# Hybrid decoder layer on eight cores: the first modulation's vectors computed on TensorE in narrow fp32 tiles, two column tiles at a time

## The chip, the cores and the metric

One Trainium2 chip, all 8 cores. Every core runs the same program on its own block of 128 tokens of the 1024, and each one also projects the blocks before its own, as far as it needs their keys and values. The time is that of the slowest core, in microseconds of the device. Lower is better.

## The reference

```python
c_act = silu(c)                                     # (1, 1024)
ada = c_act @ w_ada + b_ada                         # (1, 6144)
shift1, scale1, gate1, shift2, scale2, gate2 = split(ada, 6)
h = rms_norm(x, norm1_g) * (1.0 + scale1) + shift1
proj = h @ w_in                                     # q, k, v of both head groups, gate
x = x + gate1 * (concat(window_attention(...), retention(...)) @ w_out)
h = rms_norm(x, norm2_g) * (1.0 + scale2) + shift2
x = x + gate2 * (square(relu(h @ w_mlp1)) @ w_mlp2)
```

Model width is 1024, the hidden width 4096, everything in fp32. The change touches how shift1 and scale1 are computed, 2 x 1024 sums of 1024 products each: 8 MB of `w_ada` are read for them.

## The kernel before

**Tiling.** P is 128 and KT is 8, the number of 128 wide tiles of the model width. Activations lie with the model width on the partitions, and a projection sums over the eight k tiles. Large products are made in three fp32r passes: each operand is split into a rounded part (`_hi`, a copy on ScalarE) and the rest (`_lo`, a subtraction on VectorE), and TensorE adds hi x hi, hi x lo and lo x hi (`passes`, L443, L445, L447). One such instruction streams 512 columns.

**Stages.** The stage of this case is the first: blocks 0 to 2 of the core (FIRST = 3) are projected together onto the retention's keys and values, 1024 columns of `w_in`, kept in SBUF as `wkv_hi` and `wkv_lo`. Step k of eight needs tile k of the weights (loaded to `wkv_f`, rounded by `kv_hi(k)` on ScalarE, subtracted by `kv_lo(k)` on VectorE) and tile k of the modulated activations of three blocks: `first_scaled(k)` on VectorE multiplies by 1/rms, `first_modulated(k)` on ScalarE applies `a1` and `shift1` of tile k (L835) and rounds (L837), `first_lo(k)` on VectorE subtracts (L1145). TensorE then does 18 matmuls. Behind this stage come the projections of the own block, five more blocks, attention, retention, the output projection and the MLP, whose weights stream through ring slots of 1 MB (`raw`). Four of them exist from the start, and four more open when all eight blocks are projected.

**shift1 and scale1 before.** `mod1_steps(k)` on VectorE (L1097, L1100) multiplies, for column tile k, the 8 row tiles of `w_ada` (128 x 256: 128 columns of shift1 and 128 of scale1) with the activated `ct`, one column of `ct` each, and adds them in two accumulators `acc_k`. `mod1_sum(k)` (L1105) adds the two. TensorE sums over the partitions and turns the result into a column with two matmuls against a vector of ones (`mod1_columns(k)`, L532). `mod1_column(k)` on VectorE (L1110 to L1113) adds biases and gain and so gives `scale1`, `shift1` and `a1` of one tile.

**Order.** Each engine has its own program order, written out by hand, and engines meet through counting semaphores. VectorE's order in a step is `kv_lo(k-1)`, `mod1_steps(k+1)`, `first_lo(k-1)`, `first_scaled(k+1)`, `mod1_column(k)`, `mod1_sum(k+1)`. The squares of the later blocks (`square`, L844, on ScalarE and `add_squares`, L1127, on VectorE) are put between the steps. Ahead of the steps stand the sums of squares of the three blocks: `ht_sq` on ScalarE, two reductions on VectorE, two matmuls against ones (L521), root on ScalarE (L894) and reciprocal on VectorE (L1197).

**Loads.** All large loads are issued by SyncE's queue (SP) in one fixed order: constants, the three blocks (`x_first`, four parts), then mod1 units and `wkv` tiles in turn. Each mod1 unit is 1 MB in two transfers with runs of 512 bytes. A load waits until its ring slot was read: a slot that a mod1 unit held, until VectorE's products of it are done. GpSimd's queue loads one table of constants (0.65 MB), zeroes an accumulator once the sums of squares are there (L431) and loads the gate bias.

Of the kernel before, what the change touches and what calls it, by code (L numbers as in the profile page):

```python
# [23 lines left out]
P = 128  # L24
D = 1024
# [72 lines left out]
MOD1_STEPS = KT + 1  # L98
# [22 lines left out]
def hybrid_layer(nc, x, xt_first, xt_later, c, norm1_g, norm2_g, w_ada, b_ada, w_in, q_norm_g, k_norm_g, sinks,  # L121
                 ret_norm_g, w_out, w_mlp1, w_mlp2, consts, out):
    ctx = ExitStack()
    with ctx:
# [57 lines left out]
        acc_k = at("acc_k", [2, 2, 2 * P], ACC0)  # L182
# [91 lines left out]
        s_acck, s_col1, s_colr, s_mod1 = sem("mod1_acc"), sem("mod1_columns"), sem("mod1_columns_read"), sem("mod1_ready")  # L274
# [63 lines left out]
        def _(sp):  # L338
# [12 lines left out]
            def load(u):  # L351
# [15 lines left out]
                dst, done = raw[RAW_SLOT[n]], s_raw[RAW_SLOT[n]]  # L367
                whole = dst[:, :, :].rearrange("p a b -> p (a b)")
                if name == "mod1":
                    for j in range(2):  # L370
                        sp.dma_start(whole.rearrange("p (r j n) -> p r j n", r=KT, j=2)[:, :, j, :],
                                     w_ada_k[:, :, j * D + i * P:j * D + (i + 1) * P]).then_inc(done, 16)
# [66 lines left out]
        def _(pe):  # L439
# [77 lines left out]

            pe.wait_ge(s_ones, 1)
# [4 lines left out]

            def mod1_columns(k):

                pe.wait_ge(s_acck, MOD1_STEPS * (k + 1))
                if k >= 2:
                    pe.wait_ge(s_colr, k - 1)
                if k == 1:
                    pe.wait_ge(s_vec, 1)  # L530
                for j in range(2):
                    mm = pe.matmul(ps[:, k % 2, j:j + 1], acc_k[:, k % 2, 0, cols(j)], one[:, 0:1], start=True, stop=True)  # L532
                mm.then_inc(s_col1, 1)

            pe.wait_ge(s_vrow, 16 * 7)
            pe.wait_ge(s_ct, 1)
            pe.transpose(ps[:, B_SMALL, 64:64 + V_ROWS], vrow[0:V_ROWS, :], cst[0:V_ROWS, C_ID:C_ID + V_ROWS]).then_inc(s_vt, 1)
            mod1_columns(0)
            pe.wait_ge(s_rms, 1)
            for k in range(KT):  # L540
                pe.wait_ge(s_flo, k + 1)
                pe.wait_ge(s_kvlo, k + 1)
                for s in range(FIRST):
# [3 lines left out]
                    if s == 0 and k == 0:  # L547
                        mod1_columns(1)
                    if s == (2 if k == 0 else 0) and k + 2 < KT:
                        mod1_columns(k + 2)  # L550
                    if s == 1 and k == KT - 1:
                        pe.wait_ge(s_colr, KT)
# [255 lines left out]
        def _(act):  # L808
# [21 lines left out]
            def first_modulated(k):  # L830

                act.wait_ge(s_fsv, k + 1)
                act.wait_ge(s_mod1, k + 1)
# [55 lines left out]
            for j in range(X_PARTS):  # L889
                act.wait_ge(s_xf[j], 16)  # L890
                act.activation(ht_sq[:, x_part(j), :, :].rearrange("p a b c -> p (a b c)"),
                               ht_f[:, x_part(j), :, :].rearrange("p a b c -> p (a b c)"), ACT.Square).then_inc(s_sq, 1)
            act.wait_ge(s_ss, 1)
            act.activation(rms_f[:, :, :].rearrange("p a b -> p (a b)"), ps[:, B_TURN, 0:FIRST * P], ACT.Sqrt, bias=eps[:, :], scale=1.0 / D).then_inc(s_rms, 1)  # L894
            act.wait_ge(s_vt, 2)
            act.activation(vec[:, :], ps[:, B_SMALL, 64:64 + V_ROWS], ACT.Copy).then_inc(s_vec, 1)
# [178 lines left out]
        def _(dve):  # L1075
# [12 lines left out]
            def mod1_steps(k):  # L1088

                wait_raw(dve, ("mod1", k))  # L1090
                if k >= 2:
                    dve.wait_ge(s_col1, k - 1)
                rows = raw[RAW_SLOT[UNIT["mod1", k]]][:, :, :].rearrange("p a (r n) -> p (a r) n", r=KT // 2)
                for r in range(KT):
                    acc = acc_k[:, k % 2, r % 2, :]
                    if r < 2:
                        dve.tensor_scalar(acc, rows[:, r, :], ct[:, r:r + 1], None, ALU.mult).then_inc(s_acck, 1)  # L1097
                    else:
                        dve.wait_ge(s_acck, MOD1_STEPS * k + r - 1)
                        dve.scalar_tensor_tensor(out=acc, in0=rows[:, r, :], scalar=ct[:, r:r + 1], in1=acc, op0=ALU.mult, op1=ALU.add).then_inc(s_acck, 1)  # L1100

            def mod1_sum(k):

                dve.wait_ge(s_acck, MOD1_STEPS * k + KT)
                dve.tensor_tensor(acc_k[:, k % 2, 0, :], acc_k[:, k % 2, 0, :], acc_k[:, k % 2, 1, :], ALU.add).then_inc(s_acck, 1)  # L1105

            def mod1_column(k):

                dve.wait_ge(s_col1, k + 1)
                link(dve.scalar_tensor_tensor(out=scale1[:, k:k + 1], in0=ps[:, k % 2, 1:2], scalar=1.0, in1=vec[:, V_SCALE1 + k:V_SCALE1 + k + 1],  # L1110
                                              op0=ALU.add, op1=ALU.add))
# [371 lines left out]
```

## Time and profile before

| | us |
|---|---|
| median of 3 runs | 335.94 |
| the runs | 335.94, 336.0, 333.13 |
| the profiled execution | 339.22 |
| its span on the slowest core (core 6) | 337.4 |
| spans of all cores | 326.2 to 337.4 |
| TensorE matmul busy | 278.5 (83%) |
| VectorE busy | 256.4 (76%) |
| ScalarE busy | 178.7 (53%) |
| bytes moved | 81.00 MB, mean 240 GB/s |

The trace follows one execution. Times in it count from the first instruction of the slowest core, and the span ends with that core's last instruction. PE is TensorE, PEld its weight loads, DVE VectorE, ACT ScalarE, SPq SyncE's queue of DMA issues. An fp32 matmul appears as two instructions, an fp32r one as one. A matmul's recorded length contains the way through the array, so that neighbouring ones overlap; how many fit in a stretch is read from their starts.

### The profile page before, as it was taken

The numbers are of one execution on the slowest core, as the hardware profiler recorded it, in microseconds if no ns is written. First come the engines' busy times: TensorE is split into PE (matmuls) and PEld (weight loads), VectorE is DVE, ScalarE is ACT, GpSimd is POOL, SyncE is SP. The second block draws the span as 40 slices with busy tenths as digits, with TensorE's granted clock in tenths as the row PEclk, the third lists the DMA queues.
The fourth block names the chain that finished last, engine by engine and source line by source line (L and its number), as shares of the span: only waits on it lengthen the run. The fifth ranks groups of instructions, "written<-read, shape, count | busy, mean of one in ns | idle before, by whom it ended". The sixth has DMA issues, their size and how long they took to land.

```text
span 337.4 us, 4196 instructions; the slowest of 8 cores (326.2 to 337.4 us)
## 1 busy us (share of the span) xinstructions
PE 278.5 (83%) x1218; PEld 225.3 (67%) x1218; DVE 256.4 (76%) x340; ACT 178.7 (53%) x270; POOL 4.2 (1%) x9
## 2 busy tenths in 40 slices
PE   0130868789999799599999479989999999999995
PEld 0010757578787577368688367778888888888883
DVE  0688599994989974986888577954879679788783
ACT  1441225374939229637560076585758559468550
POOL 1030000000000000000000000000000000000000
PEclk9999999999999899969999968866888888888887
DMA  4999999991399765199199999983899999999101
GB/s 86 291 259 269 280 263 258 289 323 83 124 286 305 283 162 212 41 342 297 54 200 321 231 321 295 361 301 137 234 310 322 314 340 299 324 327 333 66 0 62
DMA packets 41773, 81.00 MB, mean 240 GB/s; under 512 B 1872, under 2 KB 19480, under 8 KB 40728
## 3 DMA queue, kind: packets, MB, share of 16 engines
q1 hardware_dynamic: 41408, 80.03, 77.2%
q0 software_dynamic: 240, 0.68, 1.1%
q8 instruction: 10, 0.16, 0.2%
q14 instruction: 11, 0.09, 0.1%
q10 hardware_dynamic: 104, 0.03, 0.0%
HBM read 80.22 MB, written 0.52 MB: 239 GB/s over the span
## 4 chain that ended last, share of the span: by engine, by line
PE 42%; DVE 21%; DMA 10%; issue 10%; ACT 10%; SPq 4%; DVEq 1%; ACTq 0%
PE ps L443 13%; PE ps L445 13%; PE ps L447 13%; DMA raw<-in_w_ada 7%; ACT ht_f L865 4%; DMA raw<-in_w_out 3%; DVE lo L1086 3%; DVE acc L1172 3%; DVE acc_k L1100 2%; ACT hi L824 2%; DVE wkv_lo L1139 2%; DVE acc L1184 2%; SPq L402 1%; PE ps L767 1%; ACT ht_hi L869 1%
## 5 line engine op out<-in xcount | busy, mean ns | idle before, releaser
L1086 DVE TENSOR_TENSOR lo<-raw,hi 128x1024 fp32r<-128x1024 f32 x86 | 100.9, 1221 | 11.8 <-ACT hi L824 11.7
L824 ACT ACTIVATE hi<-raw 128x1024 fp32r<-128x1024 f32 x86 | 85.4, 1051 | 19.3 <-DMA raw<-in_w_out 18.2
L443 PE MATMUL ps<-wkv_hi,ht_hi 128*128 128x512 f32 x128 | 43.4, 421 | 20.7 <-DVE ht_lo L1145 20.7
L445 PE MATMUL ps<-wkv_lo,ht_hi 128*128 128x512 f32 x128 | 40.8, 401 | 0.0
L443 PEld LDWEIGHTS ps<-wkv_hi,ht_hi 128*128 128x128 f32 x128 | 22.8, 196 | 26.5 <-issue 23.4
L447 PE MATMUL ps<-wkv_hi,ht_lo 128*128 128x512 f32 x128 | 40.2, 396 | 0.0
L443 PE MATMUL ps<-hi,h_hi 128*128 128x512 f32 x64 | 29.3, 458 | 1.3 <-DVE h_lo L1410 1.3
L445 PEld LDWEIGHTS ps<-wkv_lo,ht_hi 128*128 128x128 f32 x128 | 24.9, 194 | 5.6
L445 PE MATMUL ps<-lo,h_hi 128*128 128x512 f32 x64 | 28.3, 443 | 0.0
L447 PEld LDWEIGHTS ps<-wkv_hi,ht_lo 128*128 128x128 f32 x128 | 24.6, 192 | 5.6
L447 PE MATMUL ps<-hi,h_lo 128*128 128x512 f32 x64 | 28.3, 442 | 0.0
L443 PE MATMUL ps<-hi,hidt_hi 128*128 128x512 f32 x64 | 23.0, 435 | 0.0
L447 PE MATMUL ps<-hi,hidt_lo 128*128 128x512 f32 x64 | 22.9, 433 | 0.0
L445 PE MATMUL ps<-lo,hidt_hi 128*128 128x512 f32 x64 | 22.9, 433 | 0.0
L1184 DVE SCALAR_TENSOR_TENSOR acc<-raw,ct,acc 128x2048 f32<-128x2048 f32 x8 | 18.8, 2350 | 2.6 <-DMA raw<-in_w_ada 2.4
L835 ACT ACTIVATE ht_f<-ht_f,shift,a 128x384 f32<-128x384 f32 x8 | 5.7, 708 | 26.9 <-DVE a L1113 26.9
L1100 DVE SCALAR_TENSOR_TENSOR acc_k<-raw,ct,acc_k 128x256 f32<-128x256 f32 x48 | 19.7, 483 | 0.0
L865 ACT ACTIVATE ht_f<-stg,shift,a 128x128 f32<-128x128 f32 x40 | 16.4, 484 | 3.7 <-DVE stg L1134 3.7
L443 PE MATMUL ps<-hi,ht_hi 128*128 128x512 f32 x24 | 11.2, 468 | 8.1 <-DVE lo L1086 8.0
L443 PEld LDWEIGHTS ps<-hi,h_hi 128*128 128x128 f32 x64 | 14.4, 225 | 4.2 <-issue 1.6
L1056 ACT ACTIVATE hidt_hi<-ps 128x512 fp32r<-128x512 f32 x8 | 4.8, 599 | 23.2 <-PE ps L767 23.2
L1172 DVE SCALAR_TENSOR_TENSOR acc<-raw,ct,acc 128x2048 f32<-128x2048 f32 x7 | 16.4, 2348 | 0.5 <-DMA raw<-in_w_ada 0.5
(180 smaller groups left out, 439.3 us busy)
## 6 DMA issues: line engine op xcount, KB each, us to landing
raw<-in_w_mlp SPq DMA_DIRECT2D x32, 1024.0 KB, 13.8
raw<-in_w_ada SPq DMA_DIRECT2D x32, 512.0 KB, 9.5
raw<-in_w_ada SPq DMA_DIRECT2D x8, 1024.0 KB, 10.8
raw<-in_w_in SPq DMA_DIRECT2D x7, 1024.0 KB, 11.6
wkv_f<-in_w_in SPq DMA_DIRECT2D x8, 512.0 KB, 8.6
stg<-x_later SPq DMA_DIRECT2D x5, 512.0 KB, 8.3
raw<-in_w_out SPq DMA_DIRECT2D x4, 512.0 KB, 10.9
raw<-in_w_out SPq DMA_DIRECT2D x2, 1024.0 KB, 12.2
```

What stands on the lines that cost most here:

```text
L443: pe.matmul(b, thi, w, start=first, stop=False)
L445: pe.matmul(b, thi, w, start=False, stop=False)
L447: mm = pe.matmul(b, tlo, w, start=False, stop=last)
L824: act.activation(hi_half(n), raw_half(n), ACT.Copy).then_inc(s_whi, 1)
L835: act.activation(f, f, ACT.Identity, bias=shift1[:, k:k + 1], scale=a1[:, k:k + 1]).then_inc(s_ft, 1)
L865: h = act.activation(ht_f[:, k, slot, :], stg[:, s % 2, k, :], ACT.Identity, bias=shift1[:, k:k + 1], scale=a1[:, k:k + 1])
L1056: act.activation(hidt_hi[:, b % 2, :, :].rearrange("p a b -> p (a b)"), ps[:, HIDT_BANKS[b % 2], :], ACT.Copy).then_inc(s_hthi, 1)
L1086: dve.tensor_tensor(lo_half(n), raw_half(n), hi_half(n).bitcast(F32), ALU.subtract).then_inc(s_wlo, 1)
L1100: dve.scalar_tensor_tensor(out=acc, in0=rows[:, r, :], scalar=ct[:, r:r + 1], in1=acc, op0=ALU.mult, op1=ALU.add).then_inc(s_acck, 1)
L1139: dve.tensor_tensor(wkv_lo[:, k, :], wkv_f[:, k, :], wkv_hi[:, k, :].bitcast(F32), ALU.subtract).then_inc(s_kvlo, 1)
L1172: dve.scalar_tensor_tensor(out=acc0[:, :], in0=row, scalar=ct[:, r:r + 1], in1=acc0[:, :], op0=ALU.mult, op1=ALU.add).then_inc(s_acc0, 1)
L1184: dve.scalar_tensor_tensor(out=acc1[:, :], in0=row, scalar=ct[:, r:r + 1], in1=acc1[:, :], op0=ALU.mult, op1=ALU.add).then_inc(s_acc1, 1)
```

## The change

A unit of `w_ada` is cut in another way: instead of all 8 row tiles of one column tile it holds 4 row tiles of two column tiles (GROUP = 2), so that two units (UNITS = 2) make a group of two column tiles, and there are four groups. It is 1 MB as before, with runs of 1 KB. TensorE does the products: the stationary operand is one column of `ct` repeated 32 times (`c_wide`), and a matmul gives 32 equal rows of sums at the partitions `top` to `top + 32` of one PSUM bank. Shift and scale, even and odd row tiles go to four such strips. ScalarE copies the bank's 256 columns to `mrow`, and TensorE turns them to columns with one matmul per column tile against `pick`, a 128 x 2 matrix that has a one at partitions 0 and 64 (first column) and at 32 and 96 (second column): this adds the halves. VectorE then makes `scale1`, `shift1` and `a1` of two tiles at once (`mod1_group`). `mod1_steps`, `mod1_sum` and `mod1_column` go.

The orders change with it. On TensorE units 0 and 1 and columns(0) stand ahead of the sums of squares, unit 2 behind them, and unit k + 2 ahead of step k for k = 1 to 5; columns of the next group stand in the odd steps. In SP's order the unit 1 of `w_ada` comes ahead of `wkv` tile 0, and the later blocks' tokens come behind k = 4 and 6 instead of 2 and 4.

```diff
-MOD1_STEPS = KT + 1
+GROUP = 2
+GROUPS = KT // GROUP
+UNITS = KT // GROUPS
+MOD_W = 32
+def unit_rows(u):
+    i = u % UNITS
+    return range(i * KT // UNITS, (i + 1) * KT // UNITS)
...
                     if user == "mod1":
-                        sp.wait_ge(s_acck, MOD1_STEPS * j + KT)
+                        sp.wait_ge(s_unit, j + 1)
...
             load(("mod1", 0))
+            load(("mod1", 1))
             for k in range(KT):
                 sp.dma_start(wkv_f[:, k, :], w_in_k[:, k, COL_RKV:COL_RKV + D]).then_inc(s_wkv[k], 16)
-                for ahead in ((1, 2) if k == 0 else (k + 2,)):
-                    if ahead < KT:
-                        load(("mod1", ahead))
-                if k in (2, 4):
-                    load_x(3 + k // 4)
+                if k + 2 < KT:
+                    load(("mod1", k + 2))
+                if k in (4, 6):
+                    load_x(k // 2 + 1)
...
+            def mod1_unit(u):
+                g, rows = u // UNITS, unit_rows(u)
+                slot = RAW_SLOT[UNIT["mod1", u]]
+                pe.wait_ge(s_raw[slot], LOADED[UNIT["mod1", u]])
+                if u % UNITS == 0 and g:
+                    pe.wait_ge(s_mrow, g)
+                w = raw[slot][:, :, :].rearrange("p a b -> p (a b)").rearrange("p (r j n) -> p r j n", r=len(rows), j=2)
+                for i, r in enumerate(rows):
+                    for j in range(2):
+                        top = MOD_W * (2 * (r % 2) + j)
+                        mm = pe.matmul(ps[top:top + MOD_W, B_STATE, 0:GROUP * P], c_wide[:, r, :], w[:, i, j, :], start=(r < 2),
+                                       stop=(r >= KT - 2), skip_group_check=True)
+                mm.then_inc(s_unit, 1)
+            def mod1_columns(g):
+                pe.wait_ge(s_mrow, g + 1)
+                if g:
+                    pe.wait_ge(s_colr, g)
+                else:
+                    pe.wait_ge(s_vec, 1)
+                for i in range(GROUP):
+                    mm = pe.matmul(ps[:, B_SMALL, 2 * i:2 * i + 2], mrow[:, g % 2, cols(i)], pick[:, :], start=True, stop=True)
+                mm.then_inc(s_col1, 1)
...
+            pe.wait_ge(s_wide, 1)
+            mod1_unit(0)
+            mod1_unit(1)
+            mod1_columns(0)
             pe.wait_ge(s_ones, 1)
             for j in range(2):
                 pe.wait_ge(s_ssk, j + 1)
                 mm = pe.matmul(ps[:, B_TURN, 0:FIRST * P], one[:, :], ssf[:, j, :, :].rearrange("p a b -> p (a b)"), start=(j == 0), stop=(j == 1))
             mm.then_inc(s_ss, 1)
-            mod1_columns(0)
+            mod1_unit(2)
             pe.wait_ge(s_rms, 1)
             for k in range(KT):
+                if k >= 1 and k + 2 < KT:
+                    mod1_unit(k + 2)
                 pe.wait_ge(s_flo, k + 1)
                 pe.wait_ge(s_kvlo, k + 1)
...
-                    if s == 0 and k == 0:
-                        mod1_columns(1)
-                    if s == (2 if k == 0 else 0) and k + 2 < KT:
-                        mod1_columns(k + 2)
+                    if s == 0 and k % GROUP == 1 and k + 1 < KT:
+                        mod1_columns((k + 1) // GROUP)
...
+            act.wait_ge(s_unit, UNITS)
+            act.activation(mrow[:, 0, :], ps[:, B_STATE, 0:GROUP * P], ACT.Copy).then_inc(s_mrow, 1)
             act.wait_ge(s_ss, 1)
...
             for k in range(KT):
                 kv_hi(k)
                 first_modulated(k)
-                if k in (4, 6):
-                    square(3 + k // 6)
+                if k % GROUP == 1 and k + 1 < KT:
+                    mod1_rows((k + 1) // GROUP)
+                if k in (5, 7):
+                    square(3 + k // 7)
...
+            for g in range(GROUPS):
+                kv_lo(GROUP * g)
+                mod1_group(g)
+                for k in range(GROUP * (g + 1), min(GROUP * (g + 2), KT)):
+                    first_scaled(k)
+                first_lo(GROUP * g)
+                kv_lo(GROUP * g + 1)
+                first_lo(GROUP * g + 1)
+                if g >= GROUPS - 2:
+                    add_squares(g + 1)
```

## Rows read from the trace of the kernel before

**Rows 1.** Busy time by stretch: us, engines (x instructions), TensorE clock granted, DMA share, GB/s
```profile
34.80:81.90 47.10, 39.77 (x175) 32.04 (x176) 38.35 (x91) 19.32 (x26) 0.00 (x0) 1.00 0.89 262
...
226.00:333.00 107.00, 106.58 (x416) 88.75 (x416) 80.84 (x80) 67.79 (x82) 0.00 (x0) 0.80 0.75 241
```

**Rows 2.** Waits from 20 to 82 us: in total, times, longest
```profile
ACT ht_f L835 <- DVE a L1113: 26.9, 7, 7.4
...
PE ps L443 <- DVE ht_lo L1145: 20.7, 6, 13.4
```

**Rows 3.** Timeline of one step, VectorE and ScalarE: start, us, engine, line, operation
```profile
44.78 0.71 ACT L835 ACTIVATE ht_f<-ht_f,shift,a 128x384 f32<-128x384 f32 x1 [3.44 <-DVE a L1113]
...
44.94 1.22 DVE L1139 TENSOR_TENSOR wkv_lo<-wkv_f,wkv_hi 128x1024 fp32r<-128x1024 f32 x1
...
45.58 0.53 ACT L837 ACTIVATE ht_hi<-ht_f 128x384 fp32r<-128x384 f32 x1
...
46.01 1.04 ACT L828 ACTIVATE wkv_hi<-wkv_f 128x1024 fp32r<-128x1024 f32 x1
46.07 0.61 DVE L1097 TENSOR_SCALAR acc_k<-raw,ct 128x256 f32<-128x256 f32 x2
...
46.60 2.46 DVE L1100 SCALAR_TENSOR_TENSOR acc_k<-raw,ct,acc_k 128x256 f32<-128x256 f32 x6
...
48.97 0.56 DVE L1145 TENSOR_TENSOR ht_lo<-ht_f,ht_hi 128x384 fp32r<-128x384 f32 x1
...
49.91 0.15 DVE L1110 SCALAR_TENSOR_TENSOR scale<-ps,vec 128x1 f32<-128x1 f32 x1
...
50.65 1.22 DVE L1139 TENSOR_TENSOR wkv_lo<-wkv_f,wkv_hi 128x1024 fp32r<-128x1024 f32 x1
```

**Rows 4.** Timeline of TensorE in the stage: its start, the columns, steps 6 and 7
```profile
34.82 1.19 PE L443 MATMUL ps<-wkv_hi,ht_hi 128*128 128x512 f32 x2 [13.35 <-DVE ht_lo L1145]
...
39.91 0.63 PE L447 MATMUL ps<-wkv_hi,ht_lo 128*128 128x512 f32 x2
...
45.53 0.50 PE L532 MATMUL ps<-one,acc_k 128*128 128x1 f32 x4
...
72.12 0.62 PE L443 MATMUL ps<-wkv_hi,ht_hi 128*128 128x512 f32 x2
...
80.28 0.38 PE L459 MATMUL ps<-ssk,one 128*128 128x128 f32 x2
...
81.88 0.28 PE L562 MATMUL ps<-hi,ht_hi 128*128 128x256 f32 x1
```

**Rows 5.** Timeline of the sums of squares, the root and the reciprocal
```profile
17.06 1.62 PE L521 MATMUL ps<-ssf,one 128*128 128x384 f32 x2 [1.05 <-DVE ssf L1191]
...
18.76 1.28 ACT L894 ACT_TABLE_LOAD   x1 [5.02 <-PE ps L521]
...
20.73 2.55 DVE L1197 RECIPROCAL rinv_f<-rms_f 128x384 f32<-128x384 f32 x1 [0.40 <-ACT rms_f L894]
```

**Rows 6.** Timeline of the attention's fp32 matmuls: 64 row tiles, then 64 column tiles
```profile
120.52 1.13 PE L590 MATMUL ps<-kt,qt 64*128 64x256 f32 x8 [0.63 <-DVE kt L1269]
...
137.62 1.09 PE L606 MATMUL ps<-prt,kv 128*64 128x256 f32 x8
```

**Rows 7.** Two stretches by engine as in rows 1, and the second unit's first use
```profile
5.40:13.00 7.60, 0.00 (x0) 0.00 (x0) 1.55 (x1) 3.54 (x6) 0.00 (x0) 1.00 0.86 278
13.00:18.00 5.00, 2.56 (x4) 1.17 (x5) 5.00 (x6) 0.74 (x1) 0.54 (x1) 1.00 0.96 239
...
26.07 0.61 DVE L1097 TENSOR_SCALAR acc_k<-raw,ct 128x256 f32<-128x256 f32 x2 [1.73 <-DMA raw<-in_w_ada]
```

**Rows 8.** Timeline: the last unit's issue, a later block's squares, the last weight tile's landing
```profile
51.05 2.00 SPq L371 DMA_DIRECT2D raw<-in_w_ada  x2
...
62.08 1.98 DVE L1127 TENSOR_REDUCE ssk<-sqj 128x128 f32<-128x1024 f32 x1
...
64.45 1.06 ACT L828 ACTIVATE wkv_hi<-wkv_f 128x1024 fp32r<-128x1024 f32 x1 [1.20 <-DMA wkv_f<-in_w_in]
```

More of the change, by code:

```diff
@@ L181, in hybrid_layer @@
         ACC0 = room(8)
-        acc_k = at("acc_k", [2, 2, 2 * P], ACC0)
+        mrow = at("mrow", [2, GROUP * P], ACC0)
+        c_wide = at("c_wide", [KT, MOD_W], ACC0 + 2 * KB)
+        pick = at("pick", [2], ACC0 + 4 * KB)
         acc0 = at("acc0", [2 * D], ACC0)
@@ L369, in load @@
                 if name == "mod1":
+                    g, rows = i // UNITS, unit_rows(i)
                     for j in range(2):
-                        sp.dma_start(whole.rearrange("p (r j n) -> p r j n", r=KT, j=2)[:, :, j, :],
-                                     w_ada_k[:, :, j * D + i * P:j * D + (i + 1) * P]).then_inc(done, 16)
+                        first = j * D + g * GROUP * P
+                        sp.dma_start(whole.rearrange("p (r j n) -> p r j n", r=len(rows), j=2)[:, :, j, :],
+                                     w_ada_k[:, rows[0]:rows[-1] + 1, first:first + GROUP * P]).then_inc(done, 16)
                 elif name == "mod2":
@@ L522, in _ @@
             mm.then_inc(s_ss, 1)
[L524 to L537, printed above, removed]
-            mod1_columns(0)
+            mod1_unit(2)
             pe.wait_ge(s_rms, 1)
             for k in range(KT):
+                if k >= 1 and k + 2 < KT:
+                    mod1_unit(k + 2)
                 pe.wait_ge(s_flo, k + 1)
@@ L1086, in weight_lo @@
                 dve.tensor_tensor(lo_half(n), raw_half(n), hi_half(n).bitcast(F32), ALU.subtract).then_inc(s_wlo, 1)
[L1088 to L1111, printed above, removed]
-                dve.tensor_tensor(shift1[:, k:k + 1], ps[:, k % 2, 0:1], vec[:, V_SHIFT1 + k:V_SHIFT1 + k + 1], ALU.add).then_inc(s_colr, 1)
-                dve.tensor_tensor(a1[:, k:k + 1], scale1[:, k:k + 1], vec[:, V_N1 + k:V_N1 + k + 1], ALU.mult).then_inc(s_mod1, 1)
+            def mod1_group(g):
+                dve.wait_ge(s_col1, g + 1)
+                tiles = slice(GROUP * g, GROUP * (g + 1))
+                turned = ps[:, B_SMALL, 0:2 * GROUP].rearrange("p (k j) -> p j k", j=2)
+                link(dve.scalar_tensor_tensor(out=scale1[:, tiles], in0=turned[:, 1, :], scalar=1.0,
+                                              in1=vec[:, V_SCALE1 + GROUP * g:V_SCALE1 + GROUP * (g + 1)], op0=ALU.add, op1=ALU.add))
+                dve.tensor_tensor(shift1[:, tiles], turned[:, 0, :], vec[:, V_SHIFT1 + GROUP * g:V_SHIFT1 + GROUP * (g + 1)],
+                                  ALU.add).then_inc(s_colr, 1)
+                dve.tensor_tensor(a1[:, tiles], scale1[:, tiles], vec[:, V_N1 + GROUP * g:V_N1 + GROUP * (g + 1)],
+                                  ALU.mult).then_inc(s_mod1, 1)
@@ L1188, in _ @@
             dve.memset(one[:, :], 1.0).then_inc(s_ones, 1)
+            dve.wait_ge(s_cid, 32)
+            dve.tensor_tensor(pick[:, :], ident[:, 0:64:32], ident[:, 64:128:32], ALU.add)
+            dve.wait_ge(s_ct, 1)
+            dve.tensor_copy(c_wide[:, :, :], ct[:, :].unsqueeze(2).broadcast_to([P, KT, MOD_W])).then_inc(s_wide, 1)
             for j in range(2):
@@ L1192, in _ @@
                                   ht_sq[:, cols(j, KT // 2), :, :].rearrange("p k s t -> p (s t) k"), AX_X, ALU.add).then_inc(s_ssk, 1)
-            dve.wait_ge(s_ct, 1)
-            mod1_steps(0)
-            mod1_sum(0)
             dve.wait_ge(s_rms, 1)
             dve.reciprocal(rinv_f[:, :, :].rearrange("p a b -> p (a b)"), rms_f[:, :, :].rearrange("p a b -> p (a b)")).then_inc(s_rinv, 1)
+            dve.wait_ge(s_vec, 1)
             dve.wait_ge(s_rinv, 1)
             first_scaled(0)
-            dve.wait_ge(s_vec, 1)
-            mod1_column(0)
-            mod1_steps(1)
-            mod1_sum(1)
             first_scaled(1)
-            for k in range(1, KT):
-                kv_lo(k - 1)
-                if k + 1 < KT:
-                    mod1_steps(k + 1)
-                first_lo(k - 1)
-                if k + 1 < KT:
-                    first_scaled(k + 1)
-                mod1_column(k)
-                if k + 1 < KT:
-                    mod1_sum(k + 1)
-                if k in (5, 7):
-                    add_squares(3 + k // 7)
-            kv_lo(7)
-            first_lo(7)
+            for g in range(GROUPS):
[8 more added lines that the diff above has]
+                    add_squares(g + 1)
             weight_lo(0)
```

21 lines of the change are left out of this document (15 added, 6 removed).

## The prediction

> **What bounds the kernel now.** I cut the span into stages first. Only one stage holds an instruction that the diff touches: from the first projection matmul at 34.82 us to the last one of the eight k steps, behind which the next matmul stands at 81.88 us [rows 4]. In that stage VectorE is busy 38.35 of 47.10 us, TensorE 39.77, the DMA engines 0.89 of the time [rows 1], so three resources are near their limit and the waits have to decide. They say that TensorE waited 20.7 us for `ht_lo` and ScalarE 26.9 us for `a` [rows 2]: both come from VectorE. One step of VectorE shows why. From the start of one `wkv_lo` to the next, 44.94 to 50.65, are 5.71 us without a hole: `wkv_lo` 1.22, the eight products into `acc_k` (0.61 and 2.46, with overlap 3.0), `ht_lo` and the scaling 0.56 each, the three column operations and the sum of the accumulators [rows 3]. TensorE needs less for a step: 36 matmuls take from 72.12 to 80.28, 8.16 us, that is 0.227 each and 4.1 us for the 18 of a step [rows 4]. So VectorE bounds the middle of the stage, with about 1.1 us a step of TensorE waiting. The last steps of the stage, those 36 matmuls, have no hole: VectorE is ahead of TensorE there. Behind the stage all loads, conversions and matmuls follow each other through semaphores counted from this stage's end, and the last 107 us are TensorE's (106.58 busy [rows 1]). A shift of the stage's end therefore moves the end of the program by the same amount; I count it in full.
>
> **Removed.** VectorE loses the products, the sum and half of the column operations, 3.0 + 0.4 + 0.25 us a step: what remains is 1.22 + 0.56 + 0.56 and half of a 0.5 us column group, some 2.5 us a step. VectorE stops being the bound. ScalarE has per step 1.04 for `wkv_hi`, 0.71 and 0.53 for modulating [rows 3], and gets a copy of 128x256 each second step, which I put at 0.45, a little under the 0.53 of the 384 wide one: 2.5 us too. TensorE becomes the bound of most steps, and the question is how much work it gets and when it starts.
>
> **Added on TensorE: a unit.** A unit is 4 rows of tiles by 2 halves, 8 fp32 matmuls of 256 columns. The nearest rows are the two attention groups that also stream 256 fp32 columns: one fp32 matmul is two instructions there, eight instructions in two 64 row tiles go from 120.52 to their last end in 1.13 us, and eight in two 64 wide column tiles in 1.09 us, of which 0.38 is the length of the last one [rows 6]. So starts are 0.10 us apart, where the array streams 256 columns twice, 0.21 us at the upper of its two levels (2.4 GHz, against 1.2): two tiles run side by side, in rounds of about 0.21. A unit has 16 instructions on four tiles. Four abreast make 4 rounds, 0.85 us, and with about 0.1 to go into and 0.15 to come out of the narrow tiles 1.1 us. At the rate of rows 6, two abreast, it is 16 x 0.10 + 0.2 = 1.8 us. One after the other it is 16 x 0.21 = 3.4 us. I take 1.1, because in the second of rows 6 the program writes all four instructions of one tile ahead of the other's, and they still ran side by side: instructions go to a free tile, whichever stands first; the ends of the range are 0.9 and 1.8. Units 3 to 7 stand ahead of steps 1 to 5, on TensorE's path: 5 x 1.1 = 5.5 us. Units 0 to 2 run before the first step.
> The Trainium skill (TensorE: Matmul & The Clock Gate, "Part 3: Packing small matmuls") speaks against four abreast: a weight load overlaps running matmuls only in another row group, and matmuls start in program order. By the second half of it the two passes of one tile follow each other and only the second overlaps the next tile, 1.8 us a unit and 3.5 us more in the sum; that is a rival below. Rows 6 do not bear the rule out for two tiles.
>
> **The column matmuls** come four times instead of eight, at about 0.35 us in the warm stream (four instructions busy 0.50 [rows 4], the last overlapped): 3 x 0.35 within the steps.
>
> **The start.** Here the change moves three things onto one chain. Unit 1 has its data only when the second 1 MB of `w_ada` has landed, and TensorE's sums of squares now stand behind unit 0, unit 1 and columns(0). Landing: the bytes up to it are x_first 1.57 MB, two units 2.10 and constants some 0.6, 4.3 MB; delivered are 2.1 MB from 5.4 to 13 us and 1.2 to 18 us [rows 7], and with 0.27 MB/us behind that 4.3 MB are there at 21.7. In the kernel before this unit came behind one more 512 KB transfer and landed at 26.07 [rows 7], 1.8 us later than such a count gives; against that, runs of 1 KB in place of 512 B should help: the stretch with x_first, in runs of 1.5 KB, moves 278 GB/s at a share of 0.86, the one with `w_ada` 239 at 0.96. I take 21.7, with 20.5 and 23.5 as ends. From there, in order: unit 1 at the lower level, 4 x 0.43 + 0.2 = 1.9; copy with its semaphores 0.5; columns(0) 0.9; sums of squares 2.9 (the second pair alone is 1.62 [rows 5]); table load and root, from 18.76 to the reciprocal at 20.73, 1.95; reciprocal 2.55; two scalings 1.05; `wkv_lo`(0) 1.2; column group 0.5; modulate and round 1.3; `ht_lo` 0.6. The sum is 15.4, so the first projection matmul is at **37.1** instead of 34.8. Before, squares, root and reciprocal (to 23.3) lay beside the wait for that same load and cost nothing; that cover is gone, since all of it now follows the load. This takes back 2.3 us.
>
> **The steps.** Step 0 starts at the lower of TensorE's levels, after an idle stretch, as before: a pair of matmuls takes 1.19 us at 34.82 and 0.63 at 39.91 [rows 4]. Ten at 0.43 and eight at 0.227 are 6.1. Odd steps are 4.1 + 0.35, even ones 4.1. Is the data of an even step there? From the end of its group's second unit: copy 0.55, `wkv_hi` 1.05, `wkv_lo` 1.25, column group 0.5, modulate 1.35, `ht_lo` 0.6 = 5.3 us, against 4.45 + 1.1 = 5.55 on TensorE: just hidden. For step 6 it isn't: `square`(3) now stands on ScalarE ahead of `wkv_hi`(6), 1.05, and `add_squares`(3), 1.98 [rows 8], on VectorE ahead of `wkv_lo`(6), in sum 7.35 after unit 7 against 4.45, a hole of 2.9. Together: 6.1 + 3 x 4.45 + 2 x 4.1 + 2.9 + 2 x 4.1 + 0.1 = 38.85, plus the units 5.5. The stage ends at 37.1 + 38.85 + 5.5 = **81.45**, against 81.88.
>
> **Queues.** The bytes are unchanged. SP waits for units now instead of accumulators. Unit 3 is done at about 44, and the load of mod1 7, which needs its slot, was issued at 51.05 before. The later blocks' tokens are loaded two steps later in SP's order, and squared one step later, which the hole above contains. At the old rate the last `wkv` lands at 64.45 [rows 8], and mod1 7 by the same count of bytes at 59; step 7 needs the one at 71 and unit 7 the other at 65, so the load queue isn't on the path behind the start. POOL's zeroing and bias loads wait for the sums of squares, 9 us later than before; their first user is gate row 0, behind the stage. Widening c and `pick` are two small operations on VectorE, which has nothing else to do until the first squares are there.
> The Trainium skill (TensorEngine Tiling (Array Packing), "Key Properties") says that a change of tiling mode drains TensorE. I have 0.25 us a unit for that, 1.25 in the sum, from the edges of rows 6; without a drain the sum is 80.2, and with one of 0.5 us it is 82.7.
>
> **The sum** is 0.4 us less than the profiled execution's 339.22 us, of which 337.4 are its span, so 338.8. The median of the runs is 335.94, 3.3 lower; in its terms 335.5.
>
> **Rivals.**
> Earlier start and faster units. The second load lands at 20.5, units cost 0.9, and the hole of step 6 is half hidden: 1.2 + 1.0 + 1.4 more, 3.6, 331.9; with TensorE's upper level already on at step 0, another 1.6, 330.3. For it: VectorE's 20 us are gone, and the transfers have longer runs. Against it: seven microseconds of idle TensorE stand ahead of step 0.
> Slower: tiles not four abreast. At 1.8 a unit the sum is 339.0, at 3.4 it is 347.0. The point from which it is over 1% slower is 1.9 a unit. For it: no row shows more than two abreast, and the rule quoted above. Against: the pairs in rows 6. A late second load, 23.5, adds 1.8 to either.
> The change doesn't relieve anything since the stage waits for data. At a DMA share of 0.89 that is near, but the landings above leave 5 us; if transfers run 15% slower than before, the second load lands 2.5 us later and the last `wkv` at 73, 2 us behind its need in a step that has 2 us to spare: 338.0.
>
> **Numbers.** About 1% (3.4 us) is what a measurement of this kernel can tell from no change. Forecast 0.5, starved for data 0.08 (both within 1%); early start 0.24, of which 0.02 stays within 1%; tiles not abreast 0.18, all of it counted as slower together with its late loads. So faster 0.22, same 0.60, slower 0.18. The range takes in the early start, 331, and two abreast with half of the late load, 340.
>
> **What would show it.** A unit's matmuls: 16 instructions in 1.1 us warm. First projection matmul near 37, behind a chain load, unit 1, copy, sums of squares, root, reciprocal. TensorE's wait for `ht_lo` in the stage down from 20.7 to some 3 us beyond the start, in one piece ahead of step 6. The stage's end near 81.5. I am wrong if units take over 1.9 us, if the first matmul comes before 35, or if TensorE's waits stay spread over all steps.

## The result: slower by 1.4%, and the profile after

The changed kernel takes 339.87 us in the median of 4 runs (337.95 to 340.48) against 335.01 of the kernel before: a ratio of 1.014, 95% interval 1.007 to 1.021. Measured a second time beside two other kernels it came out at 1.016 (1.012 to 1.019). The forecast was 0.4 us less, a ratio of 0.999, so the sign and the size were wrong: the kernel lost 4.8 us. 339.87 us lies at the upper end of the range of 331 to 340, and that is luck: the end stood for units two abreast with half of a late load, and the units ran four abreast. The profiled execution took 340.48 us, its slowest core (core 1) has a span of 338.9. (Some executions of any of these kernels are slower, with a lower granted clock on some cores: the ratios below are of the fast ones alone, the times in us are medians of all, and two profiled executions hold such cores, at 0.88 to 0.90, namely six of the eight in that of the kernel before, and four in that of the hole filled with 20 matmuls, of which only the other four are used.)

The time by stretch first, with the columns of [rows 1]: the start, the stage and, further on, the last 107 us.

```profile
5.40:39.60 34.20, 9.85 (x58) 4.21 (x58) 12.33 (x13) 9.95 (x15) 3.32 (x4) 0.94 1.00 304
39.60:86.45 46.85, 43.96 (x238) 32.45 (x239) 21.01 (x31) 19.97 (x30) 0.00 (x0) 0.93 0.62 199
...
229.00:336.00 107.00, 96.49 (x416) 77.95 (x414) 81.05 (x81) 67.60 (x80) 0.00 (x0) 0.95 0.77 243
```

VectorE's busy time in the stage fell from 38.35 to 21.01 us, and the stage is as long as before, 46.85 against 47.10 us. But it starts at 39.59 and not at 34.82, and ends at 86.45 and not at 81.88 [rows 4]. The waits of 30 to 76 us (in total, times, longest) say where TensorE stands still:

```profile
PE ps L457 <- DVE ht_lo L1173: 7.7, 1, 7.7
...
DVE ssk L1155 <- ACT sqj L876: 5.1, 1, 5.1
```

Before, the waits for `ht_lo` were 20.7 us [rows 2], of which 13.35 stood ahead of step 0 [rows 4] and 7.3 in five of the steps. Now there are two: 7.7 us ahead of step 0 and, beyond this window, 2.74 ahead of step 6.

The start chain in the timeline of the changed kernel:

```profile
23.54 1.93 PE L543 MATMUL ps<-raw,c_wide 128*32 128x256 f32 x16 [5.17 <-DMA raw<-in_w_ada]
...
25.59 0.38 ACT L928 ACTIVATE mrow<-ps 128x256 f32<-128x256 f32 x1 [13.51 <-PE ps L543]
...
26.23 0.98 PE L555 MATMUL ps<-pick,mrow 128*128 128x2 f32 x4 [0.76 <-ACT mrow L928]
...
27.07 2.91 PE L568 MATMUL ps<-ssf,one 128*128 128x384 f32 x4
...
30.06 1.28 ACT L930 ACT_TABLE_LOAD   x1 [4.09 <-PE ps L568]
...
32.04 2.55 DVE L1226 RECIPROCAL rinv_f<-rms_f 128x384 f32<-128x384 f32 x1 [17.23 <-ACT rms_f L930]
...
37.36 0.71 ACT L867 ACTIVATE ht_f<-ht_f,shift,a 128x384 f32<-128x384 f32 x1 [4.48 <-DVE a L1140]
...
39.59 1.19 PE L457 MATMUL ps<-wkv_hi,ht_hi 128*128 128x512 f32 x2 [7.74 <-DVE ht_lo L1173]
```

Unit 1 waits 5.17 us for its load, and from its start at 23.54 everything is in series: the sums of squares at 27.07, ready since the reductions ended at 14.8, the root, the reciprocal. VectorE idles 17.23 us ahead of the reciprocal, which before ran at 20.73 beside the wait for the second load [rows 5].

The steps, and the hole ahead of step 6:

```profile
45.25 1.07 PE L543 MATMUL ps<-raw,c_wide 128*32 128x256 f32 x16
...
46.25 0.74 PE L457 MATMUL ps<-wkv_hi,ht_hi 128*128 128x512 f32 x2
...
69.27 1.05 ACT L876 ACTIVATE sqj<-stg 128x1024 f32<-128x1024 f32 x1
...
70.49 2.00 DVE L1155 TENSOR_REDUCE ssk<-sqj 128x128 f32<-128x1024 f32 x1 [5.14 <-ACT sqj L876]
...
72.42 1.21 DVE L1167 TENSOR_TENSOR wkv_lo<-wkv_f,wkv_hi 128x1024 fp32r<-128x1024 f32 x1
...
76.36 0.91 PE L457 MATMUL ps<-wkv_hi,ht_hi 128*128 128x512 f32 x2 [2.74 <-DVE ht_lo L1173]
...
78.78 1.05 PE L457 MATMUL ps<-wkv_hi,ht_hi 128*128 128x512 f32 x2
...
80.31 0.62 PE L461 MATMUL ps<-wkv_hi,ht_lo 128*128 128x512 f32 x2
```

A unit is 16 instructions in 1.07 us from first start to last end. The hole is 2.74 us, made by the squares as forecast. What follows was not forecast: the pairs of step 6 take 1.05 us, TensorE's lower level (1.2 GHz), until about 80, and only then 0.62. From the hole to the stage's end are 10.1 us here. But not every core fell. On core 6 of the same execution the hole is as long and the upper level stays:

```profile
77.21 0.70 PE L457 MATMUL ps<-wkv_hi,ht_hi 128*128 128x512 f32 x2 [2.74 <-DVE ht_lo L1173]
```

Five of the eight cores fell and took 10.1 us for the two last steps, three stayed and took 8.5. The kernel before has such a hole too, on every core, ahead of step 5, where `add_squares` stands there [rows 8] (2.78 to 2.82 us, and 3.98 on core 3, which waited for a load besides); core 6, from which the forecast was made, was one of three that stayed at the upper level:

```profile
68.83 0.70 PE L443 MATMUL ps<-wkv_hi,ht_hi 128*128 128x512 f32 x2 [2.80 <-DVE ht_lo L1145]
```

### The profile page after: what moved, and what is told of

It is laid out like the page before. It is cut to its first block, busy times and chain, and to the rows that moved or that the text cites. A ratio compares the mean times of both kernels' runs of the same rounds, so it can differ in the third digit from the quotient of the medians.

```text
span 338.9 us, 4276 instructions; the slowest of 8 cores (328.3 to 338.9 us)
## 1 busy us (share of the span) xinstructions
PE 273.1 (81%) x1330; PEld 213.0 (63%) x1330; DVE 229.8 (68%) x258; ACT 180.0 (53%) x274; POOL 4.2 (1%) x9
## 4 chain that ended last, share of the span: by engine, by line
PE 32%; DMA 24%; DVE 19%; ACT 12%; issue 9%; SPq 2%; DVEq 0%; ACTq 0%
DMA raw<-in_w_mlp 13%; PE ps L457 10%; PE ps L459 9%; PE ps L461 9%; DMA raw<-in_w_ada 9%; ACT ht_f L897 4%; DVE lo L1129 3%; DMA raw<-in_w_out 3%; DVE acc L1212 3%; ACT hi L856 3%; DVE acc L1200 3%; PE ps L543 2%; ACT ht_hi L901 1%; DVE rinv L1160 1%; ACT pr L992 1%
## 5 line engine op out<-in xcount | busy, mean ns | idle before, releaser
L856 ACT ACTIVATE hi<-raw 128x1024 fp32r<-128x1024 f32 x86 | 85.9, 1053 | 37.6 <-DMA raw<-in_w_mlp 17.7
L457 PE MATMUL ps<-wkv_hi,ht_hi 128*128 128x512 f32 x128 | 43.7, 423 | 10.6 <-DVE ht_lo L1173 10.5
L457 PE MATMUL ps<-hi,h_hi 128*128 128x512 f32 x64 | 26.6, 415 | 7.3 <-DVE lo L1129 5.3
L461 PE MATMUL ps<-hi,h_lo 128*128 128x512 f32 x64 | 25.9, 405 | 0.0
L459 PE MATMUL ps<-lo,h_hi 128*128 128x512 f32 x64 | 25.9, 404 | 0.0
L457 PE MATMUL ps<-hi,hidt_hi 128*128 128x512 f32 x64 | 21.3, 406 | 4.1 <-DVE hidt_lo L1440 4.1
L459 PE MATMUL ps<-lo,hidt_hi 128*128 128x512 f32 x64 | 21.0, 400 | 0.0
L461 PE MATMUL ps<-hi,hidt_lo 128*128 128x512 f32 x64 | 21.0, 400 | 0.0
L543 PE MATMUL ps<-raw,c_wide 128*32 128x256 f32 x128 | 11.2, 478 | 10.9 <-DMA raw<-in_w_ada 10.9
L457 PEld LDWEIGHTS ps<-hi,h_hi 128*128 128x128 f32 x64 | 12.7, 198 | 10.7 <-issue 8.4
L1167 DVE TENSOR_TENSOR wkv_lo<-wkv_f,wkv_hi 128x1024 fp32r<-128x1024 f32 x8 | 9.8, 1223 | 13.3 <-ACT wkv_hi L860 13.3
L457 PEld LDWEIGHTS ps<-hi,hidt_hi 128*128 128x128 f32 x64 | 12.2, 195 | 7.6 <-issue 5.3
```

Source lines behind the costliest of these rows:

```text
L457: pe.matmul(b, thi, w, start=first, stop=False)
L459: pe.matmul(b, thi, w, start=False, stop=False)
L461: mm = pe.matmul(b, tlo, w, start=False, stop=last)
L543: mm = pe.matmul(ps[top:top + MOD_W, B_STATE, 0:GROUP * P], c_wide[:, r, :], w[:, i, j, :], start=(r < 2), stop=(r >= KT - 2), skip_group_ ...
L856: act.activation(hi_half(n), raw_half(n), ACT.Copy).then_inc(s_whi, 1)
L1167: dve.tensor_tensor(wkv_lo[:, k, :], wkv_f[:, k, :], wkv_hi[:, k, :].bitcast(F32), ALU.subtract).then_inc(s_kvlo, 1)
```

## The experiments

The ratio is always to the kernel before, run on the same chip. "First" is the start of the first projection matmul, "end" that of the first matmul behind the stage, each the median over the eight cores of one profiled execution (over four of them for the hole filled with 20).

| kernel | first | end | ratio (95%) |
|---|---|---|---|
| before | 33.0 | 82.1 | 1 |
| changed | 39.5 | 86.6 | 1.014 (1.007 to 1.021) |
| changed, again | 39.7 | 87.1 | 1.016 (1.012 to 1.019) |
| sums of squares first | 31.6 | 79.0 | 0.990 (0.986 to 0.994) |
| later squares one step earlier | 39.8 | 83.7 | 1.006 (1.003 to 1.010) |
| both | 31.3 | 75.6 | 0.983 (0.979 to 0.988) |
| both, column groups first | 30.9 | 75.7 | 0.986 (0.979 to 0.993) |
| the same, constants later | 28.8 | 73.9 | 0.976 (0.971 to 0.981) |
| hole filled, 24 matmuls | 40.0 | 85.7 | 1.017 (1.012 to 1.022) |
| hole filled, 20 matmuls | 40.3 | 85.9 | 1.013 (1.009 to 1.017) |
| filled ahead of step 0 | 39.7 | 86.8 | 1.019 (1.014 to 1.024) |
| before, constants later | 32.9 | 81.4 | 1.002 (0.998 to 1.005) |

**Theories.** Against each other stood: the start chain costs most; the hole and the clock behind it cost most; the stage is bound by its data, or the units are too slow, and neither move helps.

**1. The sums of squares ahead of the units**, on TensorE and, with the root, on ScalarE.

```diff
-            pe.wait_ge(s_wide, 1)
-            mod1_unit(0)
-            mod1_unit(1)
-            mod1_columns(0)
             pe.wait_ge(s_ones, 1)
             for j in range(2):
...
             mm.then_inc(s_ss, 1)
+            pe.wait_ge(s_wide, 1)
+            mod1_unit(0)
+            mod1_unit(1)
+            mod1_columns(0)
             mod1_unit(2)
```

> The changed kernel with one move: TensorE's two sums of squares stand ahead of units 0 and 1 again, and ScalarE's root ahead of the copy of the first group. Theory 1 (the start chain: squares, root, reciprocal behind the second load): the sums of squares are ready at 14.8, so root and reciprocal end near 19.6, beside the load. From unit 1's end at 25.5: copy 0.5, columns 0.9, wkv_hi 1.05 and wkv_lo 1.2, column group 0.5, modulate 1.3, ht_lo 0.6. First projection matmul at 31 instead of 39.6, stage end at 78 instead of 86.5, time 8.6 below the changed kernel's 339.9: about 331, 1% below the kernel before. Theory 2 (the stage is bound by its data or by the unit matmuls, the start only waits for what comes anyway): first matmul earlier, but TensorE waits for loads in the steps and the end of the stage moves by under 3 us, time 337 or more.

Measured 333.18 us, ratio 0.990; first matmul at 31.6, end at 79.0. That is 8.0 us below the changed kernel by the ratios (0.024 x 335), 8.6 were expected. The timeline shows the cover restored: the reciprocal runs ahead of unit 1.

```profile
19.69 2.55 DVE L1226 RECIPROCAL rinv_f<-rms_f 128x384 f32<-128x384 f32 x1 [3.82 <-ACT rms_f L928]
...
23.74 1.94 PE L543 MATMUL ps<-raw,c_wide 128*32 128x256 f32 x16 [4.25 <-DMA raw<-in_w_ada]
...
28.95 0.71 ACT L867 ACTIVATE ht_f<-ht_f,shift,a 128x384 f32<-128x384 f32 x1 [1.82 <-DVE a L1140]
...
32.53 1.22 PE L457 MATMUL ps<-wkv_hi,ht_hi 128*128 128x512 f32 x2
```

Unit 1 starts at the same time as in the changed kernel, and the first projection matmul comes 7.9 us earlier in the median of the cores. Theory 2 of the expectation, bound by data, falls.

**2. The later squares one step earlier**, on ScalarE.

```diff
-                if k in (5, 7):
-                    square(3 + k // 7)
+                if k in (4, 6):
+                    square(3 + k // 6)
```

> The changed kernel with one move: the squares of the later blocks on ScalarE behind steps 4 and 6 instead of 5 and 7. Theory 1 (the hole before step 6 is made by square and add_squares between unit 7 and the next weights): the hole of 2.74 us goes, TensorE stays at the upper level in step 6 (which cost 1.8 more there), first matmul unchanged at 39.6, stage end at 82, time 4.5 below the changed kernel: 335.4. Theory 2 (the hole comes from the group chain itself, copy to ht_lo): it shrinks by a third at most, time 338.5 to 339.9.

Measured 338.21 us, ratio 1.006, 2.6 us below the changed kernel by the ratios; the end moved by 2.9, from 86.6 to 83.7. The hole shrinks from 2.74 to 0.77 us and step 6 runs at the upper level from its first pair:

```profile
66.88 1.98 DVE L1155 TENSOR_REDUCE ssk<-sqj 128x128 f32<-128x1024 f32 x1
...
75.05 0.70 PE L457 MATMUL ps<-wkv_hi,ht_hi 128*128 128x512 f32 x2 [0.77 <-DVE ht_lo L1173]
```

The hole is 0.76 to 0.78 us on all eight cores, and none of them falls. So most of the hole was made by the squares, but 0.8 us of it were the group's own chain, which my 5.3 us for it had called just hidden. 4.5 us were expected, which took every core for one that falls. The interval lies below that of the changed kernel's second measurement (1.012 to 1.019) and overlaps that of the first.

**3. Both moves.**

> Both moves of the two runs before together. Theory 1, independent losses: 8.6 + 4.5 us below the changed kernel, first matmul at 31, stage end near 73.5, time 327, some 2.4% below the kernel before. Theory 2, data bound: all of the stage's bytes at 0.30 MB/us are there at 58, and TensorE needs the last ones at 65; if they come later than I count, the stage ends at 77 or more and the time is 331 or more. Theory 3, given back later: the stage ends at 73.5, but the stages behind it wait for loads that don't come earlier; time 331 or more with an early stage end.

Measured 330.70 us, ratio 0.983; first matmul 31.3, end 75.6, where 73.5 was expected. The two moves add up (8.0 and 2.6 make 10.6; 10.3 measured). The 2 us that the end lacks are those that each move alone had lacked, 1.0 (79.0 for 78) and 1.7 (83.7 for 82). The slowest core shows a further wait:

```profile
61.30 1.07 PE L543 MATMUL ps<-raw,c_wide 128*32 128x256 f32 x16 [0.82 <-DMA raw<-in_w_ada]
...
63.15 1.06 ACT L860 ACTIVATE wkv_hi<-wkv_f 128x1024 fp32r<-128x1024 f32 x1 [0.22 <-DMA wkv_f<-in_w_in]
```

Unit 7 now waits for its load, on three of the eight cores, for 0.7 to 1.0 us.

**4. Column groups first, unit 2 behind step 0.** On top of both moves: `mod1_group(g)` ahead of `kv_lo(2g)` on VectorE, and unit 2 ahead of step 1.

> The kernel with both moves, and two more: on VectorE the column group stands ahead of wkv_lo of the even tiles, and TensorE's unit 2 stands behind step 0 instead of ahead of it (there it took 1.9 us at the lower level between the second load's use and step 0). Theory 1 (what is left is the chain from the group's copy to ht_lo, and unit 2 at the start): first projection matmul 1 to 1.5 us earlier, at about 30, the remaining hole of 0.8 us before step 6 gone, time 328.5. Theory 2 (what is left is the load queue, whose DMA share was 0.93 to 0.98 up to 70 us): TensorE waits for the last units instead, the stage's end stays at 75.6 and the time at 330.7.

Measured 330.38 us, ratio 0.986: no different from 0.983 within the intervals. The first matmul came 0.4 us earlier and the end not at all. That looks like theory 2, the loads, but the trace says otherwise: within the stage TensorE waits for no load on any core, and the 0.8 us ahead of step 6 are gone, as theory 1 has it. What came in is unit 2. It had run in the idle stretch ahead of step 0, and is now on TensorE's path with unit 3 (core 3, the slowest):

```profile
38.00 1.93 PE L543 MATMUL ps<-raw,c_wide 128*32 128x256 f32 x32
```

That is about 1 us more in the stage, which grew from 44.2 to 45.1 in the median. So the moves gave what they could and unit 2 took it; the stage here is TensorE's.

**5. The constants' load behind unit 1**, on top of that.

```diff
-            pool.wait_ge(s_xf[-1], 16)
+            pool.wait_ge(s_unit, UNITS)
             pool.dma_start(cst[:, C_DIST:], consts[:, C_DIST:]).then_inc(s_misc, 16)
```

> The kernel before this one in the list, and GpSimd's 0.65 MB of constants are loaded when unit 1 has been summed instead of when the first blocks are there. Theory 1 (the second unit's landing is set by the bytes ahead of it, on whatever queue): it lands at 22 instead of 23.5, and the first projection matmul comes 1.5 us earlier; since the bytes of the stage are the same, the end gains 0 to 1.5 us. Theory 2 (the landing is set by SP's own queue alone): unchanged.

Measured 328.89 us, ratio 0.976 (0.971 to 0.981), the lowest of all, and clear of the kernel before and the changed one; its interval touches those of the third and fourth version. TensorE started unit 1 at 22.1 instead of 23.8 in the median of the cores, the first matmul moved by 2.1 us and the end by 1.7. So the bytes on GpSimd's queue counted for the landing of a load on SP's.

**6. The same edit in the kernel before** (there behind VectorE's second unit).

> The kernel before, with GpSimd's 0.65 MB of constants loaded when VectorE has finished the second mod1 unit, nothing else. It tells whether the gain of the best version so far (0.976) could be had without the units on TensorE. Theory 1 (VectorE bounds the steps there, 5.7 us each, so an earlier load only moves the start): second unit's landing 1.5 us earlier, steps as before, time 0.995 to 1.0. Theory 2 (the start decides for it too): 0.99 or less.

Measured 335.53 us, ratio 1.002: nothing, and the first matmul did not move (32.9 against 33.0). But the edit moved more than the load. VectorE came to the second unit at 22.95 instead of 24.2 in the median, and GpSimd's zeroing, which stands behind the constants in its queue, now ran beside VectorE's first products of the third unit (core 2, the slowest):

```profile
27.55 1.82 POOL L432 MEMSET acc<- 128x2048 f32 x1
27.95 1.84 DVE L1097 TENSOR_SCALAR acc_k<-raw,ct 128x256 f32<-128x256 f32 x2
```

On all eight cores these two products took 1.83 or 1.84 us; in the kernel before they take 0.61. The 1.2 us that the load had given were lost there. So this run does not tell whether the kernel before could have the gain of the fifth version without the units on TensorE. That stays open.

**7. The hole filled**, so that TensorE has work in it while VectorE and ScalarE do what they did. First 24 matmuls of 256 columns, later 20, beside the unedited kernel.

```diff
+                if k == 6:
+                    for _ in range(24):
+                        pe.matmul(ps[:, B_STATE, 0:256], ht_hi[:, 0, 0, :], wkv_hi[:, 0, 0:256], start=True, stop=True)
                 pe.wait_ge(s_flo, k + 1)
```

> The changed kernel with 24 matmuls of 256 fp32r columns, whose result nobody reads, in the hole before step 6; the hole stays. It takes the idle time away from TensorE and nothing else. Theory 1 (TensorE falls to its lower level in the hole and runs the first nine matmuls of step 6 at it): step 6's first pair takes 0.7 us instead of 0.91 and the following pairs 0.62 instead of 1.05, stage end 1.8 us earlier, at 84.7, time 338. Theory 2 (the slow matmuls of step 6 have another cause, such as the weights' arrival): unchanged, 339.9.

```profile
76.75 3.03 PE L577 MATMUL ps<-wkv_hi,ht_hi 128*128 128x256 f32 x24
79.66 0.70 PE L457 MATMUL ps<-wkv_hi,ht_hi 128*128 128x512 f32 x2
80.20 0.63 PE L459 MATMUL ps<-wkv_lo,ht_hi 128*128 128x512 f32 x2
```

The slow matmuls of step 6 are gone, on all eight cores, so it was TensorE's level and it had fallen over 2.7 us of idleness. The stage is 1.3 us shorter on the median core, and the time was not: 1.017.

> The changed kernel once more, unedited, beside the next one on the same chip, since its ratio of 1.0142 has an interval of 0.7% to either side and comes from other runs. Theory: 1.013 to 1.017, stage end 86.6 at the median of the cores.

> The changed kernel with 20 matmuls in the hole before step 6 instead of 24, so that they end before the hole does (24 ran 0.3 us past it). Theory 1 (the level that TensorE falls to in the hole costs 1.8 us, and the stage passes it on): stage from first projection matmul to its end 1.5 to 1.8 us shorter than the unedited kernel's 47.15, and the time 1.5 us, 0.45%, below the unedited kernel beside it. Theory 2 (what the filling gives in the stage is lost elsewhere): the stage shorter, the time equal to the unedited kernel's within 0.3%.

With 20, the stage is 1.6 us shorter than in the unedited kernel (45.7 against 47.3), and the ratio is 1.013 (1.009 to 1.017) against 1.016 (1.012 to 1.019): 1 us, inside the uncertainty. Of the unedited kernel's cores in this second measurement six fell, and took 10.1 us for the last two steps, and two stayed, with 8.5. That the fallen level costs a core 1.6 us of the stage is shown; that the time gets it back is not.

**8. TensorE kept busy ahead of step 0**, with 11 fp32 matmuls in the idle 7.7 us.

> The changed kernel with 11 fp32 matmuls of 256 columns, whose result nobody reads, in the idle 7.7 us ahead of step 0. Theory 1 (TensorE's level is set by what it did just before, and a gain in the stage goes through to the end): step 0's 18 matmuls take 4.1 us instead of 5.6, the stage ends 1.5 us earlier, time 1.4 below the changed kernel's ratio of 1.0142. Theory 2, from the kernel with the filled hole, whose stage became 1.3 us shorter without a gain in time (busy work costs as much elsewhere as it gives here): step 0 at the upper level and the ratio unchanged or higher.

Measured 341.89, ratio 1.019. On six of the eight cores it didn't do what it was made for. In the timeline of the slowest

```profile
32.99 5.01 PE L572 MATMUL ps<-c_wide,one 128*128 128x256 f32 x22
41.38 0.69 PE L457 MATMUL ps<-wkv_hi,ht_hi 128*128 128x512 f32 x2 [3.38 <-DVE ht_lo L1175]
...
43.21 1.05 PE L457 MATMUL ps<-wkv_hi,ht_hi 128*128 128x512 f32 x2
```

the filling ran at the upper level, was done 3.4 us before step 0, and TensorE fell to the lower level inside step 0. The stage stayed at 47.1 us in the median. On cores 1 and 4 step 0 ran at the upper level throughout, and their stages took 46.3 and 45.5 us. That points to 0.8 to 1.6 us for step 0's level, from two cores only.

**9. The odd units in one tile.**

```diff
-                        top = MOD_W * (2 * (r % 2) + j)
+                        top = MOD_W * (2 * (r % 2) + j) if r < KT // 2 else 0
```

> The changed kernel with the eight matmuls of each odd unit all on the first of the four column tiles, so that shift1 and scale1 come out of mixed sums. Theory 1 (the four tiles work side by side): a unit of 16 instructions goes from 1.07 to 16 x 0.21 + 0.2 = 3.5 us for units 3, 5 and 7, 7.3 us for the stage. Theory 2 (small tiles are simply fast, side by side or not): 1.1 us as before.

```profile
49.42 3.64 PE L543 MATMUL ps<-raw,c_wide 128*32 128x256 f32 x16
57.79 1.07 PE L543 MATMUL ps<-raw,c_wide 128*32 128x256 f32 x16
63.37 3.97 PE L543 MATMUL ps<-raw,c_wide 128*32 128x256 f32 x16
```

3.6 to 4.0 us in one tile against 1.07 in four: the tiles do work side by side. With only the odd units like that, which leaves shift1 and scale1 as mixed sums, the stage took 55.2 us instead of 47.2 in the median and the kernel 348.96 us (one run).

## Why the prediction was wrong

**What held.** The kernel's bound before, and what goes: of TensorE's waits in the steps one is left, the hole of the squares. The unit: 1.07 us against 1.1. The Trainium skill's page TensorE: Matmul & The Clock Gate ("Part 3: Packing small matmuls") has matmuls start in program order, from which I had worked out 1.8 us for a rival; four tiles took 1.07, so the measurement decides against that reading of it, at least for fp32 matmuls of two instructions each. The start chain in its order, its lost cover and the hole ahead of step 6 (2.9 forecast, 2.74 measured) were in the forecast. And the end of the stage passes through nearly whole: over the five reorderings it moved from 86.6 to 73.9 us, 12.7 us, and the ratio from 1.014 to 0.976, 0.038 x 335 or 12.7 us. But not for the reason given, that the last 107 us are TensorE's: see the last section.

**What failed.** The sum put the stage's end at 81.45; the profiled core had it at 86.45. The five microseconds, term by term:

- **The landing of the second unit, +1.8.** I counted 21.7 from the bytes and a rate. The same count had been short for the kernel before, by 1.8 us as I wrote and by 2.4 if its own figures are added up (4.3 MB and 0.52 more, 23.7 against 26.07), which I noted and then set off against longer runs. It was 23.5, the upper end of my bounds. All cores of the changed kernel are at 22.7 to 24.1. The rate was not what failed:

```profile
5.40:23.54 18.14, 2.29 (x18) 0.90 (x19) 5.82 (x3) 4.61 (x7) 0.54 (x1) 1.00 0.98 292
...
8.61 2.84 SPq L417 DMA_DIRECT2D wkv_f<-in_w_in  x1
```

  These are 5.3 MB, at more than the 0.27 MB/us counted, and by the prediction's count only 4.3 MB had to come up to the unit's end. By this estimate at least 1 MB belonged to loads behind it in SP's order, issued from 8.61 us on, and the count had let them wait their turn. In the kernel before, core 6, on which I worked, used the unit at 26.07 [rows 7], the latest of all: the seven others did at 22.7 to 25.0, three of them after a short wait for it and four without one.
- **The chain behind it, +0.65.** 16.05 us against 15.4, small excesses of the semaphores' steps.
- **TensorE's level in step 6, +1.8.** The hole of 2.9 us was in the sum, and its consequence wasn't: on five of the eight cores, the slowest among them, matmuls behind it run at half speed. The trace of before had shown the same after its idle stretch at step 0, and I priced it there alone. Core 6 could not show it at a short hole, having stayed at the upper level over its own 2.80 us; five other cores of the kernel before had not. In the median of the cores this term therefore stands on both sides.
- **The edge of a narrow unit and the columns, +1.2 over steps 1 to 5**: a unit takes 1.25 us out of the rhythm of the matmuls, not 1.1, the columns 0.45 and not 0.35, and step 4 had a small wait. Step 0 gave 0.5 back.

A reading failed with it. The prediction puts the 20.7 us of waiting for `ht_lo` into the stage, but 13.35 of them lie ahead of it [rows 4]. In the steps there were 7.3 us to win, of which the hole of the squares, 2.8, stayed, and the five units add 6.3. So a VectorE freed of 17 us had little to give to the stage.

So the step that failed is the sum of the start and steps: most of its mechanisms were there, and four terms were too small, the landing of the second unit (21.7, measured 23.5) and the matmuls behind the hole of step 6 (8.3, measured 10.1) above all. The chance of slower, 0.18, hung on one mechanism, units not abreast, which was not what happened; the late load, which did, had been given no chance of its own but as an addition. With the landing at its upper bound the forecast's own chain ends at 38.9, 4.1 us behind core 6's 34.8, and no rival carried that. What that start costs against one with the sums of squares ahead is the 8 us of the first experiment.

**A point of the baseline.** Core 6 started its stage at 34.8 us, the median of the cores at 33.0, and from there to the stage's end were 48.5 us in the median and 47.1 on core 6. The ends agree, 82.1 and 81.9, so the sum is not hurt by it. But the start slipped by 6.5 us in the median and what follows became 1.3 us shorter (47.2), both more than core 6 alone shows.

**What stays open.** Filling TensorE's idle time made the stage shorter by 1.3 and 1.6 us, and the time by nothing that the intervals show. Whether other stretches pay for the added work can't be said from these runs. Why cores with the same hole of 2.74 us fell or stayed is not shown either, nor what later constants alone would give the kernel before.

## What to carry to other kernels

When work moves to another engine's queue, ask what stood in that queue beside a wait and now stands behind it: here a cheap reduction that had been free beside a load cost 8 us, and moving it back turned a loss of 1.4% into a gain of 1%. Price an idle hole of TensorE with the slow matmuls that may follow it, not with its own length alone, and look at all cores for whether they do. Before adding up what a change removes, split each wait by where it stands. Where a late load starts a chain, give its lateness a chance of its own. And when an experiment delays one item of a queue, look at where the items behind it go: here they ran into VectorE's products.

## What the runs showed of the hardware

Independent column tiles take fp32 matmuls side by side though each is two instructions: 16 instructions of 256 columns took 1.07 us on four tiles and 3.64 to 3.97 on one. After 2.74 to 2.81 us without a matmul TensorE was at its lower level on 11 of 16 cores in two executions of the changed kernel (pairs of 1.05 us), and still at the upper one on five; after 0.77 us it was at the upper one on all eight (0.70 and 0.62 in the second experiment); with that hole filled by other matmuls the level stayed on all eight. Work that ended 3.4 us ahead of the real one kept only its first few matmuls fast on the slowest core, and on one core, 3.08 us ahead, all of step 0.

Two VectorE products of 256 columns took 1.84 us instead of 0.61 while GpSimd zeroed 2048 columns, on all eight cores.

In the last 107 us the granted clock and not the change makes the difference between the two profiles. On core 6 of the kernel before it was 0.80, and TensorE busy 106.58 us [rows 1]. On core 4 of the same execution:

```profile
226.00:333.00 107.00, 90.78 (x410) 73.26 (x408) 80.69 (x80) 66.25 (x77) 0.00 (x0) 0.98 0.73 241
```

The changed kernel, at 0.95, had 96.49 us, and ScalarE, which rounds the weights for TensorE, waited longest for their loads:

```profile
ACT hi L856 <- DMA raw<-in_w_mlp: 17.7, 10, 3.8
```

So at the higher clock the stretch is not TensorE's alone in either kernel. From the stage's end to the end of the core are 247 us in the median for the kernel before with the later constants, whose cores had 0.96 to 0.98, and 248 for the changed kernel, at 0.94 to 0.98. At a like clock the two are equally long behind the stage, which is what lets a shift of the stage's end pass through.
